# The weights' ring from four slots to three, and the rounded pieces' buffers from four pairs to six

### What is the reference?

```python
def first_block(x, mem, ...):                 # 256 tokens, width 1024, two layers
    for layer in range(DEPTH):
        if layer % 2 == 0:
            proj = x @ even_w_in[j]
...
            mix = jnp.concatenate([y_ssd, y_rwkv], axis=-1) @ even_w_out[j]
        else:
            q, k, v = jnp.split(x @ odd_w_qkv[j], 3, axis=-1)
...
            mix = _moba_attention(q.reshape(hs), k.reshape(hs), v.reshape(hs)) @ odd_w_out[j]
        x = _layer_norm(DEEPNORM_ALPHA * x + mix, ln_mix_g[layer], ln_mix_b[layer])
        xa = _memory_cross_attention(x, mem, xa_wq[layer], xa_wkv[layer], xa_wo[layer])
        x = _layer_norm(DEEPNORM_ALPHA * x + xa, ln_xa_g[layer], ln_xa_b[layer])
        ff = _swiglu(x, ffn_w13[layer], ffn_w2[layer])
        x = _layer_norm(DEEPNORM_ALPHA * x + ff, ln_ffn_g[layer], ln_ffn_b[layer])
    return x

def second_block(x, c, ctx, c_ctx, ...):      # layer 0: convolution module, layer 1: retention
    for i in range(DEPTH):
        sh_m, sc_m, g_m, sh_f, sc_f, g_f = adaln(c, ada_w[i], ada_b[i])
        hx = modulate(x, norm_mix[i], sh_m, sc_m)
...
        x = x + g_m * ox
        x = x + g_f * swiglu_ffn(modulate(x, norm_ffn[i], sh_f, sc_f), ffn_w_gu[i], ffn_w_down[i])
...
    return x
```

### Which lines change?

Two constants change. The slots of the ring (2048 words per partition each) are three instead of four, and the pairs of piece buffers (512 words high and 512 low each) are six instead of four, so that both layouts take 12288 words per partition and everything behind them keeps its address. A load of slab s now waits until slab s - 3 is rounded, and the rounding of piece p waits until piece p - 6 is multiplied. The order of the instructions on every engine stays as it was.

```diff
--- before.py
+++ after.py
@@ -24,10 +24,10 @@
 RW_T = 26
 FFN_T = 22
 SLOT = 16 * P
-RING = 4
+RING = 3
 PARTS = 4
 PIECE = 4 * P
-PIECES = 4
+PIECES = 6
 BASE, SBUF = 4160, 57344
 ALPHA = 4.0 ** 0.25
 EPS5, EPS6, LNX_EPS = 1e-5, 1e-6, 64e-5
```

### What did one profiled run look like?

How to read it: one execution, slowest core, us unless ns; L and a number is a source line. 1 busy time by engine, 2 the same in 40 slices (tenths; PEclk the granted TensorE clock), 3 DMA queues, 4 the chain that set the end, 5 groups by cost and what they waited for, 6 DMA issues and landing times.

```text
span 2617.6 us, 39225 instructions
## 1 busy us (share of the span) xinstructions
PE 2411.5 (92%) x16572; PEld 2144.7 (82%) x16572; DVE 1457.9 (56%) x2496; ACT 1147.0 (44%) x2160; POOL 78.4 (3%) x56
## 2 busy tenths in 40 slices
PE   8987999989899897998997997899999899998999
PEld 8976888789799895998996844687787689988999
DVE  7766444455565555546656997533433543346665
ACT  5552222346455554545544244332232333345554
POOL 0012222000000000000000000000000000000000
PEclk9998999999899997999998997999999999999999
DMA  6423545434254541433543200122321232124444
GB/s 251 151 81 106 179 176 180 174 145 163 84 189 158 180 166 47 162 133 131 185 144 103 97 32 1 65 97 69 116 92 67 92 145 81 65 97 161 162 164 143
DMA packets 49311, 329.38 MB, mean 126 GB/s; under 512 B 5360, under 2 KB 6512, under 8 KB 15344
## 3 DMA queue, kind: packets, MB, share of 16 engines
q1 hardware_dynamic: 46944, 320.19, 34.2%
q10 hardware_dynamic: 2192, 6.69, 0.7%
HBM read 325.80 MB, written 1.05 MB: 125 GB/s over the span
## 4 chain that ended last, share of the span: by engine, by line
PE 82%; DVE 11%; ACT 5%; issue 1%; DMA 0%; SPq 0%; ACTq 0%; DVEq 0%
PE psum L366 64%; DVE conv L2302 3%; PE psum L1497 2%; PE psum L924 2%; PE psum L1152 2%; DVE piece_lo L354 2%; PE psum L1141 2%; PE psum L1149 1%; ACT piece_hi L332 1%; PE psum L2421 1%; DVE rstd L1585 1%; DVE norm_tiles L1595 1%; PE psum L1488 1%; PE psum L1696 1%; PE psum L930 1%
## 5 line engine op out<-in xcount | busy, mean ns | idle before, releaser
L354 DVE TENSOR_TENSOR piece_lo<-ring,piece_hi 128x512 fp32r<-128x512 f32 (+1 forms) x1100 | 712.4, 652 | 828.3 <-ACT piece_hi L332 814.5
L332 ACT ACTIVATE piece_hi<-ring 128x512 fp32r<-128x512 f32 (+1 forms) x1100 | 653.8, 599 | 941.7 <-PE psum L366 931.7
L366 PE MATMUL psum<-modulated_hi,piece_hi 128*128 128x512 f32 (+1 forms) x1152 | 401.3, 348 | 38.6 <-DVE modulated_lo L1621 26.5
L366 PE MATMUL psum<-x_hi,piece_hi 128*128 128x256 f32 x1392 | 399.3, 287 | 27.4 <-DVE piece_lo L354 14.0
L366 PE MATMUL psum<-modulated_lo,piece_hi 128*128 128x512 f32 (+1 forms) x1152 | 397.3, 345 | 0.0
L366 PE MATMUL psum<-modulated_hi,piece_lo 128*128 128x512 f32 (+1 forms) x1152 | 396.3, 344 | 0.0
L366 PE MATMUL psum<-x_lo,piece_hi 128*128 128x256 f32 x1392 | 395.2, 284 | 0.0
L366 PE MATMUL psum<-x_hi,piece_lo 128*128 128x256 f32 x1392 | 395.1, 284 | 0.0
L366 PEld LDWEIGHTS psum<-x_hi,piece_hi 128*128 128x128 f32 x1392 | 268.5, 193 | 32.7 <-DVE piece_lo L354 16.4
L366 PEld LDWEIGHTS psum<-modulated_hi,piece_hi 128*128 128x128 f32 x1152 | 220.3, 191 | 72.3 <-issue 40.7
L366 PEld LDWEIGHTS psum<-x_lo,piece_hi 128*128 128x128 f32 x1392 | 268.5, 193 | 0.7 <-issue 0.5
(11 more groups left out here) (400 smaller groups left out, 3789.3 us busy)
## 6 DMA issues: line engine op xcount, KB each, us to landing
ring<-in_w_ada SPq DMA_DIRECT2D x48, 1024.0 KB, 4.8
ring<-in_w SPq DMA_DIRECT2D x44, 1024.0 KB, 4.8
ring<-in_gu SPq DMA_DIRECT2D x44, 1024.0 KB, 4.8
ring<-in_w_ret SPq DMA_DIRECT2D x24, 1024.0 KB, 4.8
ring<-in_w_in SPq DMA_DIRECT2D x23, 1024.0 KB, 4.8
ring<-in_w SPq DMA_DIRECT2D x32, 704.0 KB, 4.1
ring<-in_down SPq DMA_DIRECT2D x32, 704.0 KB, 4.0
ring<-in_w_kv SPq DMA_DIRECT2D x16, 1024.0 KB, 4.8
```

What stands on the lines that cost most here:

```text
L332: act.activation(k.piece_hi[p % PIECES][:, 0:hi - lo], k.ring[s % RING][:, lo:hi], ACT.Copy).then_inc(*m.up("piece_hi"))
L354: dve.tensor_tensor(k.piece_lo[p % PIECES][:, 0:hi - lo], k.ring[s % RING][:, lo:hi], k.piece_hi[p % PIECES][:, 0:hi - lo].bitcast(F32), A ...
L366: ins = pe.matmul(out, l, r, start=start and q == 0, stop=stop and q == 2)
```

### How long did it take before?

| | before |
|---|---|
| median of three executions | 2623.32 us (2617.95 to 2626.47) |
| the profiled execution's own time | 2619.04 us |
| its span in the trace | 2617.6 us |
| TensorE, matmuls | 2411.5 us (92%) |
| VectorE | 1457.9 us (56%) |
| ScalarE | 1147.0 us (44%) |
| rounding high (ScalarE, L332) | 653.8 us, 1100 pieces |
| rounding low (VectorE, L354) | 712.4 us, 1100 pieces |
| bytes moved by DMA | 329.38 MB, mean 126 GB/s |

### Did it help?

Faster: a run takes 1.1% less time than it did.

| | before | after |
|---|---|---|
| median of three executions | 2623.32 us | 2590.78 us (2587.72 to 2593.54) |
| ratio, 95% interval | | 0.9885 [0.9869, 0.9900] |
| the profiled execution's own time | 2619.04 us | 2593.54 us |
| its span in the trace | 2617.6 us | 2592.1 us |
| TensorE, matmuls | 2411.5 us | 2411.7 us |

The account below looks back on a forecast made before the run. The prediction took the kernel to be bound by TensorE's matmuls. About 18 us at matrix ends plus 4 us of low-piece waits gave 2623 - 22 = 2601 us, set to 2604 us for new waits, range 2588 to 2624.

Parts of the forecast that it names:

- the main mechanism: Roundings on ScalarE and VectorE: six buffers let the last piece be rounded two pieces earlier, removing 1.33 us before a result.
- The ends of matrices: Where the next matrix's last first-slab piece is rounded ahead of the result: some 14 ends, about 18 us gained.
- TensorE's wait for rounded pieces: TensorE's wait for low pieces, 27.5 us in 14 gaps: most stays, 4 us counted as gain.
- Giving some of the gain back: Behind stages: some hidden work comes back as new waits, so 2604 us instead of 2601 us.
- The ring: Weight loads: losing the fourth slot should cost nothing; three slots leave 11 us, transfers land in 4.8 us.
- The rival of the prediction: At the start and down projections, late slabs stall TensorE: 20 waits of 2 us, 2653 us; slower given 0.09.

### Why was the prediction right, and where its terms were off?

The prediction was 2604 us (2588 to 2624), faster with 0.74; measured were 2590.78 us against 2623.32 us. The direction and the main mechanism were right. The time lies 2.8 us inside the lower bound, though: a term of 9.7 us was missing from the sum, and it was the width of the range that covered it.

**The main cause.** ScalarE and VectorE work strictly in program order, and a rounding that waits for a piece buffer to come free stood ahead of work that TensorE needed next. Both kernels execute the same instructions; the extra pairs only let that rounding happen earlier. In the two traces the gaps of TensorE at the ends of matrices shrank by 16.7 us in all, those of the retention (with the slower matmuls behind them) by 9.7 us, and the rest grew by 0.9 us, which makes the 25.5 us between the spans. The proof is in the waits: with six pairs, but the old wait put back for one piece at the end of each matrix, the kernel took 2611.39 us (ratio 0.9966 [0.9953, 0.9979] against 0.9885 for the change), and the gaps at the ends that had shrunk by 16.7 us were back but for 0.9 us. The Trainium skill says as much of the queues: the page "PSUM — Partial Sum Buffer", section "Engine vs sequencer instructions", calls those of ScalarE and VectorE strict FIFO. The trace agrees: ScalarE waited 931.7 us for TensorE in front of roundings before and 472.6 us after, with other instructions of its own behind them.

**The ends of matrices: mechanism right, size near.** The prediction took 14 ends at 1.33 us, about 18 us. The trace has 11 gaps shorter by 1.0 us or more (13.7 us) and 8 by 0.3 to 0.52 us (3.1 us), together 16.7 us with the sums unrounded. The commonest gain at an end is 1.26 us and not 1.33 us, as instructions that follow each other on VectorE overlap by 0.09 us there: a rounding of 0.69 us starts at 693.42 us and the add behind it at 694.02 us. At three of the 11 (3.4 us) TensorE waited for the next matrix's rounded pieces themselves.

**TensorE's wait for rounded pieces: size right, but counted twice.** The prediction added 4 us of TensorE's 27.5 us wait for low pieces to the 18 us at the ends. The wait fell to 23.1 us. But 3.4 us of that fall are at these three of the 11 ends, so that only some 1 us comes on top of them.

**The retention: missed, and the largest miss.** The prediction looked for the blocked rounding only ahead of a result at the end of a matrix, and put the middle of the stages at nothing. In the retention, layer 1 of the second block, the rounding of the first piece of the next slab was blocked in the same way, until TensorE was 1.42 us into its slab. VectorE's work on the score weights (L2604 to L2615) was queued behind it, and in one of two places a table load and a square root of ScalarE too. TensorE's wait for these weights vanished (2.27 and 2.98 us between the starts of two matmuls became 0.12 us each), and one more wait, ahead of the layer's output product, fell by 1.1 us. There was a second price to the two gaps: behind each the granted clock fell, and the 32 matmuls that followed (L2421) took 8.85 us instead of 6.91 us. This is the granted clock (after the busy time of TensorE) in the stretch before:

```profile
2290.00:2294.00 4.00, 3.69 (x9) 0.57 0.49 168
2294.00:2299.00 5.00, 5.00 (x24) 1.00 0.18 75
```

and over the same matmuls after, at 1.00, which is 2.4 GHz:

```profile
2273.00:2280.00 7.00, 7.00 (x34) 1.00 0.36 143
```

All three places of the retention are worth 9.7 us, of which 6.1 us are the waits and 3.6 us the slower matmuls (counted here from the first of the 32 to the start of the next product). With the old waits everywhere but at the ends of matrices they were as before, to 0.02 us, and that kernel took 2608.68 us.

**Giving some of the gain back: it happened, but was small.** The prediction took 3 us off for new waits behind the stages. One wait for a low piece behind a stage did grow, from 2.71 to 3.46 us. As a net, everything outside the ends and the retention lost 0.9 us, with half-clock stretches at other places but of the same sum (192.4 us before, 192.3 us after).

**The ring: right.** With the slot taken away and the buffers left at four pairs the kernel took 2617.74 us, ratio 1.0001 [0.9984, 1.0018]. The queue waited for a free slot for over 2100 us in every trace, loads of 1 MB landed in 4.8 us, and no late slab held TensorE up after the kernel's start. The rival of the prediction, late slabs where the loads crowd, is thereby excluded at this depth. Two slots were not tried.

**Depth is not the cause.** With five pairs instead of six the kernel took 2589.73 us, ratio 0.9883 [0.9860, 0.9906]. With five, the last rounding waits for the last but one piece, 12 matmuls or 1.4 us before the slab's end, and that hides the 1.33 us of rounding at most places; the sixth pair still took 2.3 us off the gaps of TensorE, which the times do not show. **Nor is it VectorE's order alone:** with four pairs, but VectorE taking the last result ahead of its last rounding, the kernel took 2613.66 us, ratio 0.9975 [0.9963, 0.9987]. This recovered 1.26 us at three ends, 0.69 to 0.80 us at three more and 0.16 us at one where ScalarE has a rounding, squares and a table load on the path: 6.1 us of the 16.7 us. The table load took 1.28 us there; the Trainium skill, page "ScalarE: Activation LUTs", section "What ACT_TABLE_LOAD costs", measures it at about 1283 ns, and the trace agrees.

What stays open: the two halves of the change gave 13 us (ends) and 9 us (the rest) by themselves and about 30 us together. A rough estimate from the recorded clocks suggests that the difference is mostly clock and not waits. Time multiplied by the mean granted clock, averaged over the executions, is 2524.6 us before (nineteen executions), 2506.6 us with the ends alone (six), 2515.4 us with the rest alone (eight) and 2497.4 us with the change (three). These are gains of 18.0, 9.2 and 27.2 us, and the first two add up to the third. The estimate treats every stretch at half the clock as if TensorE alone set its length, and no run isolates the clock.

### What carries over to other kernels?

When engines wait in program order, ask of each wait for a buffer what stands behind it in that engine's queue: work done ahead for later must not block on the slowest engine in front of work that this engine needs now. Ask it in the middle of a stage too, and not only at its end. Here one more buffer was enough, as it moves the release ahead by more than the blocked work takes (1.4 us against 1.33 us); the next one brought nothing that the times show. Words for such a buffer can come from a ring whose loads wait for slots nearly all the time; here three slots of four were enough.

### What did the runs show of the hardware?

A gap of TensorE can cost more than its length, but need not. In the retention a gap of 2.27 us was followed by a stretch with a mean granted clock of 0.57 in 4 us, between its two levels of 1.2 and 2.4 GHz, and the next 32 matmuls took 1.94 us longer. Four of the kernels kept the two gaps there (the kernel before, the one with three slots and four pairs, the one with the new waits at the ends alone, and the one with VectorE's changed order). The clock fell behind seven of these eight gaps; behind the eighth, which was 2.98 us long like the same gap before, the 32 matmuls took 7.17 us instead of 8.86 us. The reverse was seen as well. Around a wait of 3.3 us before, the granted clock was full; after, the same wait was 0.3 us shorter, and the mean granted clock was 0.87 over the 10 us (before, then after):

```profile
1805.00:1815.00 10.00, 6.74 (x30) 1.00 0.22 68
```

```profile
1790.00:1800.00 10.00, 7.04 (x28) 0.87 0.20 72
```

So the sum of half-clock time did not fall with the gaps (192.4 and 192.3 us), and which gap the clock falls behind is not read from its length alone. I had also not expected how well the gaps of two executions match: those that the kernel with three slots and four pairs left as they were agree to 0.02 us in sums over three, eight and eleven places, while whole executions of the kernel before differ by up to 13.4 us (2613.92 to 2627.36 us in nineteen).
